# Query projections early in a chunk, short uses of a background PSUM bank placed inside long ones, and banks given by end of use

**Trace summary.** The page is one execution under the profiler, slowest core; times in us unless marked ns, Lnnn a source line. Parts: engine busy times, 40 slices in busy tenths (PEclk is TensorE's granted clock), DMA queues, the critical chain, the costliest instruction groups (busy, mean ns, idle before and its releaser), DMA issues.

```text
span 2517.2 us, 82771 instructions; the slowest of 8 cores (2504.0 to 2517.2 us)
## 1 busy us (share of the span) xinstructions
PE 2222.0 (88%) x29881; PEld 1208.8 (48%) x30224; DVE 1169.6 (46%) x2872; ACT 2108.0 (84%) x2337; POOL 637.0 (25%) x1065
## 2 busy tenths in 40 slices
PE   4877889989998999898989999898989898999886
PEld 3544444444454445444544445454545454555443
DVE  3765567566665666566655651313222222222212
ACT  3546778878787878887878789999999999999996
POOL 2781333233413342233323330202010101010100
PEclk9998899999999999999999999999999999999999
DMA  9934122221122211222112111001010101010100
GB/s 276 300 118 154 63 79 80 72 82 66 63 72 73 83 55 65 79 76 73 65 64 81 64 39 36 27 28 37 19 45 10 45 10 45 11 45 11 44 2 35
DMA packets 81573, 169.44 MB, mean 67 GB/s; under 512 B 15776, under 2 KB 36000, under 8 KB 81184
## 3 DMA queue, kind: packets, MB, share of 16 engines
q1 hardware_dynamic: 81184, 164.12, 19.6%
HBM read 120.04 MB, written 44.04 MB: 65 GB/s over the span
## 4 chain that ended last, share of the span: by engine, by line
PE 39%; ACT 25%; issue 11%; POOL 10%; DVE 10%; DMA 2%; SPq 1%; another core or an unknown queue 1%; DVEq 1%; ACTq 0%; POOLq 0%
ACT arena L809 24%; PE psum L623 13%; PE psum L649 13%; PE psum L794 4%; PE psum L757 3%; PE psum L699 2%; POOL arena L1102 2%; DVE arena L1001 2%; POOL arena L1096 2%; POOL arena L1097 1%; POOL arena L1099 1%; POOL arena L1101 1%; DVE arena L921 1%; DMA ysp<-arena 1%; PE psum L674 1%
## 5 line engine op out<-in xcount | busy, mean ns | idle before, releaser
L809 ACT ACTIVATE arena<-psum 128x1024 bf16<-128x1024 f32 x2048 | 1981.4, 1054 | 220.2 <-PE psum L623 170.9
L623 PE MATMUL psum<-arena 64*128 64x256 bf16 x8192 | 831.4, 280 | 111.0 <-ACT arena L809 103.5
L649 PE MATMUL psum<-arena 128*128 128x65 bf16 x16384 | 895.1, 198 | 0.9 <-ACT arena L809 0.7
L649 PEld LDWEIGHTS psum<-arena 128*128 128x128 bf16 x16384 | 640.5, 99 | 455.3 <-issue 455.3
L623 PEld LDWEIGHTS psum<-arena 64*128 64x128 bf16 x8192 | 258.0, 94 | 572.2 <-issue 549.0
L794 PE MATMUL psum<-arena 128*128 128x512 bf16 x656 | 213.0, 381 | 16.8 <-DVE arena L984 13.0
L1065 DVE TENSOR_TENSOR arena<-psum,arena 128x512 f32<-128x512 f32 x96 | 66.2, 690 | 315.9 <-PE psum L794 268.7
L1019 DVE COPY arena<-psum 128x512 f32<-128x512 f32 x96 | 66.2, 689 | 305.3 <-PE psum L757 242.7
L1148 POOL TENSOR_SCALAR arena<-arena 128x8 f32<-128x8 f32 x48 | 9.6, 200 | 657.9 <-DVE arena L994 656.4
L1096 POOL TENSOR_TENSOR arena<-arena 128x128 f32<-128x128 f32 (+1 forms) x96 | 61.3, 638 | 417.1 <-DVE arena L1001 320.9
L1126 POOL TENSOR_SCALAR arena<-arena 128x1 f32<-128x1 f32 x96 | 21.6, 225 | 529.7 <-DVE arena L913 490.5
(11 more groups left out here) (88 smaller groups left out, 2206.1 us busy)
## 6 DMA issues: line engine op xcount, KB each, us to landing
arena<-xs SPq DMA_DIRECT2D x80, 512.0 KB, 3.6
arena<-xp SPq DMA_DIRECT2D x64, 512.0 KB, 5.3
yp<-arena SPq DMA_DIRECT2D x32, 512.0 KB, 2.7
hts<-arena SPq DMA_DIRECT2D x48, 256.0 KB, 4.8
arena<-hts SPq DMA_DIRECT2D x24, 512.0 KB, 3.7
arena<-w_in SPq DMA_DIRECT2D x32, 256.0 KB, 8.0
yo<-arena SPq DMA_DIRECT2D x16, 512.0 KB, 2.6
arena<-mt SPq DMA_DIRECT2D x24, 256.0 KB, 4.3
```

The source lines that it names most:

```text
L623: ins = e.matmul(bank(b)[:, o:o + 256], kT[jb][64 * ab:64 * ab + 64, kt * 128:(kt + 1) * 128], qT[C % 2][64 * ab:64 * ab + 64, hp, :], sta ...
L649: ins = e.matmul(acc(H, t, ab), pT[i % 3][:, o:o + 128], vx[jb][:, kt, ab, :], start=(kt == 0 and t == 0 and ab == 0), stop=(kt == nkt(C) ...
L809: e.activation(pT[i % 3][:, 0:512 * len(g)], bank(S_BASE[i % 2], len(g)), AF.Exp, scale=0.125).then_inc(S["ex"], 1)
```

**Starting point.**

- time, median of 2 runs: 2563.84 us (2541.05 to 2586.63)
- time of the profiled execution: 2518.78 us
- its span, slowest core (core 4): 2517.2 us
- spans of the 8 cores: 2504.0 to 2517.2 us
- granted TensorE clock, by core: 0.964 to 0.968
- PE busy: 2222.0 us (88%)
- ACT busy: 2108.0 us (84%)
- DVE busy: 1169.6 us (46%)
- POOL busy: 637.0 us (25%)
- DMA: 67 GB/s on average

**Computes.**

```python
def _mixer_layer(x, ln_w, w_in, q_norm, k_norm, w_f, b_f, w_out):
    h = _rmsnorm(x, ln_w)
    q, k, v, g_a, u_f, g_f = jnp.split(jnp.einsum("bsd,de->bse", h, w_in), SPLITS, axis=-1)
    q = _apply_rope(_rmsnorm(q.reshape(B, S, 8, 64), q_norm), cos, sin)
    k = _apply_rope(_rmsnorm(k.reshape(B, S, 2, 64), k_norm), cos, sin)
    y_attn = _block_attention(q, k, v) * jax.nn.silu(g_a)      # full softmax attention
    y_four = _fourier_mix(u_f, w_f, b_f) * jax.nn.silu(g_f)    # FFT over tokens and channels
    return x + jnp.einsum("bse,ed->bsd", concat([y_attn, y_four]), w_out)
# then a final _rmsnorm; x_prompt is (8, 4096, 1024), x_sample (2, 8192, 1024)
```

**Patch.** In `window(C)` both "q" of the next chunk come before the "out" work that used to part them, "qn" of both follow by the middle of the window, and "fx" and "fo" are moved later. A new pass `inside_long` takes each short use (SHORT) out of the list and puts it after part 3 or 6 of the next use of 8 parts, or part 2 of a use of 5; the ones that the next long use needs are put before it. A bank is no longer given in turn: a use takes, of the banks with no open use, the one whose last use ended first in the list.

```diff
@@ -190,27 +190,30 @@
     add(prev, ("yt", B + 1))
     add(True, ("tg", "gf", C, 0), *parts("gf", C, 1))
     add(nxt, ("hl", C + 1))
-    add(True, ("fx", C, 0), ("eg", "gf", C, 0), ("tg", "gf", C, 1))
+    add(True, ("eg", "gf", C, 0), ("tg", "gf", C, 1))
     add(prev, *parts("out", B, 0))
-    add(True, ("fx", C, 1), ("eg", "gf", C, 1))
+    add(True, ("eg", "gf", C, 1))
     add(nxt, *parts("q", N))
+    add(True, ("fx", C, 0))
+    add(nxt, ("qq", N))
+    add(nxt, *parts("q", N + 1))
+    add(True, ("fx", C, 1))
+    add(nxt, ("qn", N), ("qq", N + 1))
     add(prev, *parts("out", B, 1))
-    add(nxt, ("qq", N))
     add(True, ("fo", C, 0))
     add(prev, ("os", B))
-    add(nxt, *parts("q", N + 1))
+    add(nxt, ("qn", N + 1))
+    add(prev, *parts("out", B + 1, 0), ("of", B))
     add(True, ("fx", C, 2))
-    add(nxt, ("qn", N))
-    add(prev, *parts("out", B + 1, 0), ("of", B))
-    add(nxt, ("qq", N + 1))
+    add(nxt, *parts("ga", N))
+    add(nxt, ("tg", "ga", N))
     add(True, ("fx", C, 3))
-    add(nxt, *parts("ga", N))
+    add(nxt, ("qt", N))
     add(prev, *parts("out", B + 1, 1))
-    add(nxt, ("tg", "ga", N))
+    add(nxt, ("eg", "ga", N))
     add(True, ("fo", C, 1))
-    add(nxt, ("qn", N + 1))
     add(prev, ("os", B + 1))
-    add(nxt, ("qt", N), *parts("ga", N + 1), ("eg", "ga", N), ("tg", "ga", N + 1))
+    add(nxt, *parts("ga", N + 1), ("tg", "ga", N + 1))
     add(prev, ("of", B + 1))
     add(nxt, ("qt", N + 1), ("eg", "ga", N + 1))
     if C == 0:
@@ -282,6 +285,33 @@
 
 
 SLOTS = (0, 2, 4)
+SHORT = ("fx", "fo", "kt", "qt", "yt", "tr")
+INSIDE = {8: (3, 6), 5: (2,)}
+
+
+def inside_long(xs):
+
+
+    out, held = [], []
+    for x in xs:
+        if x[0] in SHORT:
+            if x[0] == "tr" and x[-1]:
+                held[-1].append(x)
+            else:
+                held.append([x])
+            continue
+        if x[0] == "out" and x[-1] == 0 and ["yt", x[1]] in [list(u[0]) for u in held]:
+            while held:
+                out += held.pop(0)
+        if x[0] == "kg" and x[-1] == 0 and ("tr", x[1], 0) in [u[0] for u in held]:
+            while held:
+                out += held.pop(0)
+        out.append(x)
+        if held and x[0] in PARTS and x[-1] in INSIDE.get(PARTS[x[0]], ()):
+            out += held.pop(0)
+    for u in held:
+        out += u
+    return out
 
 
 def make_plan():
@@ -324,7 +354,7 @@
         c += cost(x)
     bg = []
     for C in range(NCH):
-        m = beside_long(merge(window(C), sides[C])) if C < NC_P else window(C)
+        m = inside_long(beside_long(merge(window(C), sides[C])) if C < NC_P else window(C))
         lo, hi = GROUP_OF[C, 0, 0], GROUP_OF[C, 3, nkt(C) - 1]
         tot = float(sum(cost(x) for x in m))
         if C == 0:
@@ -400,21 +430,25 @@
 
 
 BANK, BEFORE, LAST_USE = {}, {}, {}
-_n, _banks = 0, list(range(8))
-for _x in PLAN:
+_banks, _ended, _open = list(range(8)), {b: b - 8 for b in range(8)}, {}
+for _i, _x in enumerate(PLAN):
     if _x[0] == "A" and len(_banks) == 8:
         PRE_USE = dict(LAST_USE)
-        _banks, _n = BG, 0
+        _banks = BG
     _key = None
     if _x[0] in ("y1", "kt", "qt", "yt", "fx", "fo"):
         _key = _x
     elif _x[0] in PARTS and _x[-1] == 0:
         _key = _x[:-1]
     if _key is not None:
-        BANK[_key] = _banks[_n % len(_banks)]
+
+        BANK[_key] = min((_ended[b], b) for b in _banks if b not in _open.values())[1]
         BEFORE[_key] = LAST_USE.get(BANK[_key])
         LAST_USE[BANK[_key]] = _key
-        _n += 1
+        _open[_key] = BANK[_key]
+    _key = _x[:-1] if _x[0] in PARTS else _x
+    if _key in _open and (_x[0] not in PARTS or last_part(_x)):
+        _ended[_open.pop(_key)] = _i
 
 
 GATE = {}
```

**Outcome.** Slower: a run takes 2.4% more time than it did.

The change made the kernel slower: 2581.58 us (median of 11 runs) against 2516.89 us (median of 10, measured again with it), a ratio of 1.024 with a 95% interval of 1.022 to 1.027. The forecast was 2477 us and faster. Times here are medians of all runs of a kernel, of which some fell in a slower state of the chip, and ratios are of the undisturbed runs alone, so a ratio can differ a little from the quotient of two times.

What follows compares the result with a forecast made beforehand. It took TensorE's fixed order to set the pace beside the prompt chunks, and ScalarE, untouched, beside the sample chunks. From 2541 us it took 58 + 16 - 10 = 64 us, giving 2477 us, range 2435 to 2535.

Steps and rivals of the forecast that it cites:

- 64 exponentials and 4 tanh take 68 us against a chunk of 82: Prompt chunks: ScalarE's work of 68 us fits in the 82 us chunk, so ScalarE does not stop the gain.
- The gain that it named: Prompt stage, TensorE: query transpose's wait for GpSimd's rotation goes, about 58 us; half the bank waits come back, 16 us.
- 58 + 16 - 10 = 64 us: Over 16 chunks: 58 us from the query transpose, 16 us from bank waits, less 10 us of new waits.
- the first term: Query transpose: TensorE's wait for GpSimd's rotation, 3.7 us a chunk, goes; 16 chunks, about 58 us.
- the two terms: 58 us from the query transpose's wait and 16 us from half of 33 us of bank waits, over 16 chunks.
- Its base: Whole kernel before the change: the lower run of before, 2541 us, from which the net gain was taken.
- Its rival: Prompt stage: closer copies and earlier "q" stall TensorE 5 us a chunk; time within 2%, near 2530 us; chance 0.36.
- the wait that the forecast feared at "q": TensorE at "q", nearer to the load of its activations: part of 10 us of new waits, shared with "fo".

**Why the prediction was wrong.**

**It said that beside the sample chunks nothing that the change moves lies on ScalarE's path. This is the step that failed.** The gates' tanh run on ScalarE, in the same queue as the exponentials, and the change moved three of the four in a sample chunk nearer to the matmuls that they depend on: from 11, 2 and 4 groups behind to one. ScalarE then stood 1.2 to 2.0 us before each. This is the main cause of the measured outcome: with each tanh put three groups behind its gate and all else of the change kept, the kernel took 2420.9 us, a ratio to before of 0.9615, where the change as made took 2581.6 us; a sample chunk fell from 130.3 to 120.7 us. With the tanh alone moved near in the kernel before, that kernel went from 2519.2 to 2648.3 us. The Trainium skill says in "PSUM — Partial Sum Buffer", section "Engine vs sequencer instructions", that ScalarE's queue is a strict FIFO; the trace agrees: an exponential whose scores lay ready stood behind the 2.05 us wait.

**It counted ScalarE by busy time.** "64 exponentials and 4 tanh take 68 us against a chunk of 82" leaves out that a tanh waiting for its copy holds up ready exponentials. The old profile had this wait (34.9 us in 800 us before the tanh line), and it cost nothing there: with the tanh put off to three groups in the kernel before, a prompt chunk stayed at 82.0 us, for the 2.9 us wait before one tanh only shortened the wait for scores at the query transpose behind it (4.0 us with the tanh late, 1.2 us before). Once those stalls were gone, the tanh waits, grown from 3.5 to 6.9 us a chunk, held the chunk at 82.3 us all the same; with the tanh late it took 76.1 us. The same tanh wait was slack in one kernel and the limit in the next.

**It left the clock out.** In the sample stage the stall also stops TensorE for 1.6 to 2.5 us, and behind most of these gaps the granted clock falls to its 1.2 GHz level: 105 us at half clock in the sample stage against 35. Eight value matmuls took 0.62 us instead of 0.42 and the exponentials waited for scores. With idle TensorE given 1.7 us of useless matmuls in each stall, half clock in that stage went to zero and the kernel to 2552.4 us, 29 us less, with the stalls of ScalarE unchanged. So by estimate about 3 of the 7.6 us that a sample chunk lost are clock. The Trainium skill, "TensorE: Matmul & The Clock Gate", Part 1, section "What's actually happening", says that activity is what releases the throttle; this pair of runs agrees.

**The gain that it named is real, and with the tanh out of the way larger than its sum.** The wait of the query transpose for the rotation went (36.3 us in 800 us to none) and of 20 us of bank waits 5.6 stayed, where it had half staying. It put 58 + 16 - 10 = 64 us on this (the first term is 59 us by its own rows); with the tanh late in both kernels the rest of the change is worth 2502 - 2421 = 81 us. It was wrong to price the two terms one by one: the new order alone earned 12 us and the short uses inside long ones, with the new bank rule, 16 us. The order alone turned the transpose's wait into bank waits of 2.4 us a chunk, and the other part alone left 3 us a chunk at the transpose, 1.2 of them for the rotation and 1.9 for a bank.

**Its base was a high run.** It subtracted its 64 us from 2541 us; eight further runs of the kernel before took 2513.7 to 2517.7 us. From the 2517 us measured with the change the same 64 us give 2453 us, so as a gain the forecast missed by 129 us and not by the 105 us between 2477 and 2581.6.

**Its rival** had new stalls of TensorE in the prompt stage, at banks and at the load of activations, and at worst no change, near 2530 us. It was right that the prompt chunks would keep no gain (82.3 us against 82.1), but the bank waits did not come; ScalarE's tanh took the gain there, and the loss was in the sample stage.

Open is chunk 0, which takes 104.9 us instead of 100.2, and 104.8 us with the late tanh too: that cost is not the tanh's. Its trace has the wait that the forecast feared at "q": TensorE stands 4.5 us for the load of its activations, on the slowest core, which it does not in the kernel before. Other waits moved there as well, and no run shows that this one is the cost. With the late tanh, the new order alone and the other part alone have the longer chunk 0 too (105.5 and 104.1 us).

**What to carry to other kernels.**

When work is moved in a list that several in-order engines walk, look at each dependent item on the busiest engine and count the groups between it and its producer; here ScalarE stood 1.2 to 2.9 us at none or one group, 0.3 to 0.6 us at two, and at most 0.2 us, mostly nothing, at three or more. An item that only passes through the bottleneck's queue, like a 0.63 us tanh, belongs late, however early its input is made. And compare waits, not busy times: a wait that is slack today is the next limit when the stalls beside it go.

**What the runs showed of the hardware.**

In the sample stage the granted clock fell to its lower level behind most idle gaps of TensorE of 1.6 to 2.5 us, about 12 us or more apart. Counted over the 8 cores and chunks 16 to 22, a spell at half clock began within 6 us of the start of 194 of 224 such gaps in the changed kernel and of 51 of 56 in the kernel before (1.8 to 2.1 us). It was not each time: with the tanh alone moved near in the kernel before, it was 114 of 224 gaps of 1.6 to 2.1 us. Behind gaps of 0.7 us, with the tanh late in the changed kernel, it was 10 of 112. A spell lasted 4.2 us on average (105.1 / 25.2) in the changed kernel. Gaps that were filled with 15 matmuls of 240 columns, which took 1.7 us, brought no spell at all.

By estimate, from how late each exponential started, the longer stalls of ScalarE cost a sample chunk of the changed kernel 4.4 us, and the half clock behind them 3.1 us more. That loss fell on ScalarE too: behind one such stall its next exponentials found their scores late by 0.4 to 0.5 us.
